# Hybrid decoder layer: sample states updated between the down projection's blocks, transposed decay sums in three bf16 parts, one exponential for four heads

### What is the reference?

```python
# x += W_out [ SSD heads | pooling groups ](RMSNorm(x) W_in);  x += ConvFFN(RMSNorm(x));  final RMSNorm
dt = jax.nn.softplus(dt_raw + dt_bias)                 # (b, T, 24)
a = -jnp.exp(a_log)
# ssd_scan, in chunks of 128 positions
acum = jnp.cumsum(dtc * a, axis=2)
diff = acum[:, :, :, None] - acum[:, :, None]
decay = jnp.exp(jnp.where(causal, diff, -jnp.inf))     # (b, chunk, l, s, head)
mix = cb[..., None] * decay * dtc[:, :, None]
y_diag = jnp.einsum('bclsgr,bcsgrp->bclgrp', mix, xc)
# one step of a sample:  h = exp(dt a) h + dt x B ;  y = h C    (24 heads x 64 x 64 for each sample row)
u = hn @ w_up                                          # 1024 -> 2 x 2816, then a width 3 conv
x = x + (jax.nn.silu(gate) * val) @ w_down
return y_prompt, y_sample, ssm_prompt, ssm_sample, ...
```

### Which lines change?

1. The update `h = dec h + dt x B` of the sample states and their store leave the mixer stage, which keeps the product with C and its sum. In the feed-forward stage the states are loaded again: 16 pieces for each of the first three tiles, five, five, six and none beside the four down blocks, in a ring of four buffers.
2. The sums of dt A are formed transposed, with f32 matmuls, head by head on the partitions, positive and negative with ln dt added; three bf16 parts are split off by ScalarE and VectorE. The decay of four heads becomes two matmuls of 512 columns and four of 128.
3. With the key's term added on TensorE there is one exponential of 128x512 for four heads.

```diff
@@ decay_mm
-            for h in range(4 * k, 4 * k + 4):
-                A = ps[:, 2 + k % 2, (h % 4) * 128:(h % 4 + 1) * 128]
-                e.matmul(A, bc(dtA16[t % 2][:, 0, hj:hj + 1], [128, 128]), tri16[:], start=True, stop=False)
-                e.matmul(A, bc(dtA16[t % 2][:, 1, hj:hj + 1], [128, 128]), tri16[:], start=False, stop=False)
-                m = e.matmul(A, identb[:], negtri[:], start=False, stop=True)
+            whole = ps[:, 2 + k % 2, :].rearrange("p (h t) -> p h t", h=4)
+            e.matmul(whole, identb[:], bc(negtri[:].unsqueeze(1), [128, 4, 128]), start=True, stop=False)
+            e.matmul(whole, part[t % 2][:, 2 + j, :], bc(pick[:, 4 * k:4 * k + 4].unsqueeze(2), [128, 4, 128]), ...)
+            for h in range(4 * k, 4 * k + 4):
+                m = e.matmul(ps[:, 2 + k % 2, ...], bc(pick[:, h:h + 1], [128, 128]), part[t % 2][:, j, :], ...)
@@ small_mm
-                e.matmul(ps[:, 7, 0:2 * H], tri[:], dtA[:])
-                e.matmul(ps[:, 7, 2 * H:4 * H], ones[:], dtA[:])
+                for a in range(2):
+                    e.matmul(ps[:, 6, 384 + ...], bc(tri[:, 127:128], [128, 128]) if a else tri[:], dtA4[:, :, 0, 0:H])
+                for j in range(2):
+                    A = dtA4[:, j].rearrange("p a h -> p (a h)")
+                    e.matmul(ps[:, 7, j * 128:(j + 1) * 128], A, tri[:])
+                    e.matmul(ps[:, 7, 256 + j * 128:384 + j * 128], A, ntri[:], start=True, stop=False)
+                    e.matmul(ps[:, 7, 256 + j * 128:384 + j * 128], lndt4[:, j]..., ident[:], start=False, stop=True)
@@ decay_exp (ScalarE)
-            for h in range(4 * k, 4 * k + 4):
-                m = e.activation(EM[...][:, h % 4, :], ps[:, 2 + k % 2, ...], AF.Exp, bias=nacum[t % 2][:, hj:hj + 1], scale=1.0)
+            e.activation(EM[(6 * c + k) % 4][:].rearrange("p h t -> p (h t)"), ps[:, 2 + k % 2, :], AF.Exp)
+        def acum_first(e, c):
+            e.activation(part[t % 2][:].rearrange("p a l -> p (a l)"), ps[:, 7, :], AF.Copy)
@@ dt_sums, acum_parts (VectorE)
+            e.tensor_tensor(rest[64:128], ps[64:128, 7, :]..., part[t % 2][64:128], ALU.subtract)
+            e.tensor_copy(part[t % 2][64:128], rest[64:128])
+            e.tensor_tensor(part[t % 2][96:128], rest[96:128], part[t % 2][96:128], ALU.subtract)
@@ state_step (VectorE, mixer stage)
-                e.scalar_tensor_tensor(Hs[i % 2], Hs[i % 2], dec_r[:, s:s + 1], Tb, ALU.mult, ALU.add)
@@ GpSimd, mixer stage
-                e.tensor_tensor(Tb, bc(dtx_r[:, s, rows]...), bc(B_r[:]...), ALU.mult)
@@ feed-forward stage
+    def updates(t, j):
+        first = 16 * t + (0, 5, 10, 16)[j]
+        return range(first, first + (5, 5, 6, 0)[j]) if t < LAST else range(0)
+        def update_load(e, i):
+            if i >= 4:
+                e.wait_ge(*h_st[i % 4].after(i - 4))
+            e.dma_start(out=Hf[:, i % 4, :], in_=ssm_in[...]).then_inc(*g_ld[i % 4].did(i))
+        def update_store(e, i):
+            e.wait_ge(*g_dve.after(i))
+            e.dma_start(out=ssm_out[...], in_=Hf[:, i % 4, :]).then_inc(*h_st[i % 4].did(i))
+        def update_rows(e, t, j):
+            for i in updates(t, j):
+                update_store(e, i)
+                if 2 <= i < NIT - 2:
+                    update_load(e, i + 2)
+        def update_state(e, i):
+            e.wait_ge(*g_ld[i % 4].after(i))
+            e.wait_ge(*g_pool.after(i))
+            e.scalar_tensor_tensor(Hf[:, i % 4, :], Hf[:, i % 4, :], dec_r[:, s:s + 1], Tf[:, i % 2, :], ALU.mult, ALU.add)
@@ SyncE, feed-forward stage, tile t
                 load_residual(e, t, 1)
+                if t == 0:
+                    for i in range(4):
+                        update_load(e, i)
                 for j in range(4):
                     if t < LAST and j + 2 < len(norm_blocks(t + 1)):
                         load_rows(e, t + 1, j + 2)
+                    update_rows(e, t, j)
                     store_rows(e, t, j)
                     if j < 2:
                         load_residual(e, t, j + 2)      # waits for the store of rows j, the same buffer
@@ GpSimd, feed-forward stage, after the 22 pairs of tile t
+                for j in range(4):
+                    for i in updates(t, j):
+                        update_term(e, i)
@@ VectorE, feed-forward stage, tile t
                     for j in range(4):
                         residual_rows(e, t, j)
                         hn_evict2(e, t + 1, j, 128)
                         if j:
                             final_rows(e, t, j - 1)
+                        for i in updates(t, j):
+                            update_state(e, i)
                     final_rows(e, t, 3)
```

More of the change, by code:

```diff
@@ L124, in build_pass @@
     tri = sb(st, "tri", [128, 128])
-    ones = sb(st, "ones", [128, 128])
     negtri = sb(st, "negtri", [128, 128], BF16)
-    tri16 = sb(st, "tri16", [128, 128], BF16)
+    pick = sb(st, "pick", [128, H], BF16)
     vecA = sb(st, "vecA", [128, 112])
@@ L134, in build_pass @@
     eps_t = sb(st, "eps_t", [128, 1])
+    dtx_r = sb(st, "dtx_r", [128, 3, P])
+    dec_r = sb(st, "dec_r", [128, 3])
+    B_r = sb(st, "B_r", [128, NST])
     n1w = vecA[:, 0:8]
@@ L176, in build_pass @@
     h_ld = [signal(f"h_ld{i}", 16) for i in range(2)]
-    h_st = [signal(f"h_st{i}", 16) for i in range(2)]
+    h_st = [signal(f"h_st{i}", 16) for i in range(4)]
+    g_ld = [signal(f"g_ld{i}", 16) for i in range(4)]
+    g_pool = signal("g_pool")
+    g_dve = signal("g_dve")
     h_pool = signal("h_pool")
@@ L339, in build_pass @@
     dt_tok = [sb(pst, f"dt_tok{i}", [128, 2 * H]) for i in range(2)]
-    lndt = [sb(pst, f"lndt{i}", [128, 2 * H]) for i in range(2)]
     sm = [sb(pst, f"sm{i}", [128, 3, 2 * H]) for i in range(2)]
-    nacum = [sb(pst, f"nacum{i}", [128, 2 * H]) for i in range(2)]
-    dtA = sb(pst, "dtA", [128, 2 * H])
-    dtA16 = [sb(pst, f"dtA16{i}", [128, 2, 2 * H], BF16) for i in range(2)]
+    dtA4 = sb(pst, "dtA4", [128, 2, 4, 32])
+    lndt4 = sb(pst, "lndt4", [128, 2, 4, 32])
+    ntri = sb(pst, "ntri", [128, 128])
+    part = [sb(pst, f"part{i}", [128, 4, 128], BF16) for i in range(2)]
     w2 = [sb(pst, f"w2{i}", [128, 2 * H]) for i in range(2)]
@@ L347, in build_pass @@
     xw = sb(pst, "xw", [128, SSDW], BF16)
+    rest = xw[:, 0:1024].bitcast(F32).rearrange("p (a l) -> p a l", a=4)
     CBsb = sb(pst, "CBsb", [128, 4, 128], BF16)
@@ L518, in decay_mm @@
             if k == 0:
-                wait(e, dt_dve, t, "lo")
+                wait(e, dt_dve, t, "parts")
                 wait(e, y_dve, c - 2, "ycat", 2)
@@ L526, in decay_mm @@
                 wait(e, ssd_act, c, "E", k - 2)
+            whole = ps[:, 2 + k % 2, :].rearrange("p (h t) -> p h t", h=4)
+            e.matmul(whole, identb[:], bc(negtri[:].unsqueeze(1), [128, 4, 128]), start=True, stop=False, skip_group_check=True)
+            e.matmul(whole, part[t % 2][:, 2 + j, :], bc(pick[:, 4 * k:4 * k + 4].unsqueeze(2), [128, 4, 128]),
+                     start=False, stop=False, skip_group_check=True)
             for h in range(4 * k, 4 * k + 4):
-                A = ps[:, 2 + k % 2, (h % 4) * 128:(h % 4 + 1) * 128]
-                hj = j * H + h
-                e.matmul(A, bc(dtA16[t % 2][:, 0, hj:hj + 1], [128, 128]), tri16[:], start=True, stop=False)
-                e.matmul(A, bc(dtA16[t % 2][:, 1, hj:hj + 1], [128, 128]), tri16[:], start=False, stop=False)
-                m = e.matmul(A, identb[:], negtri[:], start=False, stop=True)
+                m = e.matmul(ps[:, 2 + k % 2, (h % 4) * 128:(h % 4 + 1) * 128], bc(pick[:, h:h + 1], [128, 128]),
+                             part[t % 2][:, j, :], start=False, stop=h % 4 == 3, skip_group_check=True)
             m.then_inc(*ssd_mm.did(c, "decay", k))
@@ L665, in chan_transpose @@
                 wait(e, chan_dve, t, "Bz")
+                wait(e, dt_dve, t, "sums")
             else:
@@ L693, in small_mm @@
                 wait(e, dt_dve, t, "dtA")
-                e.matmul(ps[:, 7, 0:2 * H], tri[:], dtA[:])
-                e.matmul(ps[:, 7, 2 * H:4 * H], ones[:], dtA[:]).then_inc(*dt_mm.did(t, "acum"))
+                for a in range(2):
+                    e.matmul(ps[:, 6, 384 + 2 * a * H:384 + 2 * (a + 1) * H].rearrange("p (j h) -> p j h", j=2),
+                             bc(tri[:, 127:128], [128, 128]) if a else tri[:], dtA4[:, :, 0, 0:H])
+                for j in range(2):
+                    A = dtA4[:, j].rearrange("p a h -> p (a h)")
+                    e.matmul(ps[:, 7, j * 128:(j + 1) * 128], A, tri[:])
+                    e.matmul(ps[:, 7, 256 + j * 128:384 + j * 128], A, ntri[:], start=True, stop=False)
+                    m = e.matmul(ps[:, 7, 256 + j * 128:384 + j * 128], lndt4[:, j].rearrange("p a h -> p (a h)"), ident[:],
+                                 start=False, stop=True)
+                m.then_inc(*dt_mm.did(t, "acum"))
         def pool_proj(e, c, half):
@@ L916, in _ @@
             e.wait_ge(*const_made.total())
```

(88 more changed lines are left out.)

8 lines of the change are left out of this document (removed).

### What did one profiled run look like?

One profiled execution on the slowest core, in us unless ns is written; L12 is line 12 of the kernel. 1 busy time (PEld: TensorE's weight loads), 2 busy tenths in 40 slices (PEclk: granted clock), 3 DMA queues, 4 the chain that ended last, 5 costly groups with the idle time before them and its releaser, 6 DMA issues. The chain is left out here.

```text
span 1220.9 us, 30531 instructions; the slowest of 8 cores (1215.1 to 1220.9 us)
## 1 busy us (share of the span) xinstructions
PE 1074.2 (88%) x8161; PEld 646.3 (53%) x8243; DVE 887.7 (73%) x1719; ACT 844.6 (69%) x1865; POOL 414.2 (34%) x907
## 2 busy tenths in 40 slices
PE   2378779888899888989887889999999999989997
PEld 1365566666666666666665434444444444445554
DVE  1356788888888888888886439936993699348873
ACT  4078778777877878778786258846884688457742
POOL 4221533344334434433243048502640264013310
PEclk9779999999999999999999899999999999989999
DMA  9780292212212122122169859614001400220003
GB/s 184 111 120 9 51 171 85 83 54 96 71 53 80 68 82 71 58 78 73 61 126 179 159 141 160 112 69 140 1 1 70 138 1 2 69 96 37 2 13 122
DMA packets 55691, 100.68 MB, mean 82 GB/s; under 512 B 8065, under 2 KB 35641, under 8 KB 55412
## 3 DMA queue, kind: packets, MB, share of 16 engines
q0 software_dynamic: 20640, 30.07, 17.3%
q1 hardware_dynamic: 34022, 65.12, 16.2%
q10 hardware_dynamic: 862, 3.54, 1.0%
HBM read 104.09 MB, written 25.76 MB: 106 GB/s over the span
## 5 line engine op out<-in xcount | busy, mean ns | idle before, releaser
L2568 PE MATMUL ps<-hnA,WA 128*128 128x512 bf16 x1408 | 310.4, 381 | 6.3 <-DVE hnA L2308 3.9
L2301 DVE SCALAR_TENSOR_TENSOR A<-R,vecB,A 128x512 f32<-128x512 f32 x352 | 243.5, 747 | 34.4 <-ACT A L2465 27.9
L2568 PEld LDWEIGHTS ps<-hnA,WA 128*128 128x128 bf16 x1408 | 136.4, 98 | 169.5 <-issue 10.5
L1503 DVE SCALAR_TENSOR_TENSOR Acc<-Rst,vecA,Acc 128x256 f32<-128x256 f32 x384 | 172.2, 512 | 43.2 <-ACT Acc L1069 32.3
L497 PE MATMUL ps<-hnA,WA 128*128 128x256 bf16 x1280 | 172.0, 282 | 12.8 <-ACT Acc L1069 12.8
L2448 POOL COPY halo<-R 128x2 f32<-128x2 f32 x176 | 83.6, 475 | 283.2 <-ACT R L2464 277.8
L2360 PE MATMUL ps<-w_dn_sb,actT 128*128 128x512 bf16 x688 | 152.2, 379 | 2.4 <-DVE actT L2292 1.5
L497 PEld LDWEIGHTS ps<-hnA,WA 128*128 128x128 bf16 x1280 | 124.5, 101 | 40.6 <-issue 18.2
L2464 ACT ACTIVATE R<-ps 128x512 f32<-128x512 f32 x176 | 105.3, 598 | 54.0 <-PE ps L2568 40.9
L2465 ACT ACTIVATE A<-ps,vecB 128x512 f32<-128x512 f32 x176 | 136.2, 774 | 0.0
L1879 POOL COPY Rst<-halo 128x3 f32<-128x3 f32 x128 | 31.9, 251 | 278.3 <-DVE Acc L1503 261.9
(11 more groups left out here) (270 smaller groups left out, 1914.9 us busy)
## 6 DMA issues: line engine op xcount, KB each, us to landing
WA<-w_up POOLq DMA_DIRECT2D x10, 1024.0 KB, 23.3
xres<-x_p SPq DMA_DIRECT2D x16, 512.0 KB, 4.9
x2s<-xres SPq DMA_DIRECT2D x16, 512.0 KB, 2.8
WA<-x2s SPq DMA_DIRECT2D x16, 512.0 KB, 4.2
y_p<-WA SPq DMA_DIRECT2D x16, 512.0 KB, 3.2
xin<-x_p SPq DMA_DIRECT2D x13, 512.0 KB, 4.0
Hs<-st_ssm SPq DMA_DIRECT2D x48, 128.0 KB, 2.1
ssm_s<-Hs SPq DMA_DIRECT2D x48, 128.0 KB, 1.8
```

What stands on the lines that cost most here:

```text
L1503: e.scalar_tensor_tensor(Acc[n % 6], Rst[n % 4][:, k:k + T1], cw(k, CONV_ORDER[n % 16]), Acc[n % 6], ALU.mult, ALU.add).then_inc(*conv_dve ...
L2301: e.scalar_tensor_tensor(At(half, fc), Rt(half, fc)[:, k:k + T2], fw(k, cc), At(half, fc), ALU.mult, ALU.add).then_inc(*up_dve.did(t, fc, ...
L2568: m = e.matmul(ps[:, 2 * half + fc % 2, :].rearrange("p (a b) -> p a b", a=2), w_up_of(kc, cc), hnA[:, :, kc, :], start=kc == 0, stop=kc == 7)
```

### What were the times without the change?

| what | value |
| --- | --- |
| time, median of 3 | 1225.64 us (1225.29 to 1229.19) |
| the profiled execution's own time | 1222.45 us |
| its span, slowest core (core 6) | 1220.9 us |
| busy: PE / DVE / ACT / POOL | 1074.2 / 887.7 / 844.6 / 414.2 us |
| DVE, residual sum, 128x512 f32 from PSUM (L2317) | 690 ns each |
| DVE, hnA from PSUM, 128x512 (L2308) | 681 ns each |
| ACT, copy of one bank of PSUM, 128x512 f32 (L2464) | 598 ns each |
| PE, f32 matmul of 128x128 (L620) | 275 ns each |
| state piece, 128 KB, load / store, issue to landing | 2.1 / 1.8 us |
| GpSimd, dt x B of one piece (L1932, 60 to 630 us) | 694 ns each |

### What was predicted before the run?

TensorE was taken to have 72 us open in the mixer stage, partly waiting for ScalarE and VectorE, and no slack in the feed-forward stage. 1225.6 - 22 + 30 gave about 1234 us, range 1208 to 1252.

### What happened to the run time?

Slower: a run takes 1.9% more time than it did.

The changed kernel takes 1249.28 us, median of four, against 1225.47 us: ratio 1.0187, 95% interval [1.0156, 1.0218], 23.8 us slower. (One execution of the four, at 1403.02 us, is in the median and not in the ratio.) The profiled execution has a span of 1247.5 us, against 1220.9 us before.

The account below looks back on a forecast made before the run.

Parts of the forecast that it names:

- the size of a tile's loss: Feed-forward stage: the next tile's up projection starts 9 to 11 us later, for three tiles, about 30 us lost.
- 823.59 to 829: First tile's down blocks: the residual sum of block 2 moves from 823.59 to about 829, behind late state pieces.
- The third group: Updates behind block 3's residual load: two more round trips on SyncE's queue, about 5 us again.
- The queue order: Feed-forward stage: SyncE's queue decides; state transfers stand behind block 2's residual load, which waits until 819.88 for a store.
- The mixer's gain: Mixer stage: TensorE's 72 open microseconds fall to about 40, 22 us gained net.
- 50 us of ScalarE's time: Mixer stage: one exponential over a bank takes about 0.6 us, not 1.15 us per four heads, freeing about 50 us.

Follow-up runs that it names:

- the decay part alone: Transposed sums in three parts and one exponential for four heads, sample states left in the mixer stage, against the kernel before: 1227.32 us, ratio 1.0025.

### Why was the prediction right in direction and wrong in size?

The forecast was 1234 us, the sum of 22 us gained in the mixer stage and 30 us lost in the feed-forward stage, with a range of 1208 to 1252. Measured: 1249.3 against 1225.5 us, 23.8 us slower; in the traces 17.7 us gained and 44.4 us lost. The time lies in the range, but the forecast change of 8 us is only a third of the measured one.

**The main cause: VectorE waits for state pieces that aren't at hand.** A group of five or six updates stands in VectorE's fixed order between a down block's row work and the next residual sum, has two pieces loaded at its start, and loads the others two ahead. VectorE waited 79.6 us for them, and TensorE stood 15.3 and 16.2 us idle before the second and third tiles, where it had stood 1.3 and 2.6 us. With the move of the states alone the kernel took 1249.2 us (ratio 1.0216); with seven buffers, loads five ahead and groups of six, five and five, and otherwise all of the change, it took 1219.5 us (ratio 0.9960), and the three tiles lost 9.6 us in place of 44.2 us. The forecast named this mechanism.

**The step that failed: the size of a tile's loss.** The forecast put it at 9 to 11 us, about 5 us for each of the second and third groups of updates between the down blocks, 30 us for three tiles. The tiles lost 14.8, 16.6 and 12.8 us, 44.2 us. Most of the error lies in the second group. It made the residual sum of block 2 8.5, 10.2 and 7.0 us late in the three tiles, 25.7 us in all, where the forecast's 823.59 to 829 is 5.4 us a tile. The term that was too small is the time until the group's third piece, the first that isn't at hand, can be used: the forecast had its load go out near 821 and land 4 us later. In the first tile it went out 1.2 us later than that (804.30, or 822.2 on the scale of the kernel before) and was used 5.9 us after its issue; in the second and third tiles it took 7.7 and 5.1 us, each time behind a residual load and a row load of 512 KB each. The 3.9 us from there to the residual sum were as forecast. The third group was nearly right: it added 7.0, 4.2 and 6.1 us, and its third piece was used 4.3, 3.8 and 3.8 us after its issue. In the first two tiles only the residual load went out just ahead of it, in the third the row load too, and it was not slower for that; why the second group's third piece took longer than that is open.

**A term that the forecast didn't have.** Behind each long gap TensorE ran for a while at its lower clock, 0.84 and 0.87 of full speed over the next 15 us. The up projection that followed took 78.4 and 77.9 us in place of 76.2 us, 3.8 us for the two tiles. Some 2.6 us came back, as the next tile's up projection followed the late residual sum of block 3 more closely than before.

**The queue order was overrated.** The forecast said that SyncE's queue decides, since state loads stand behind a residual load that waits for a store. With the state pieces issued from ScalarE instead, the kernel still took 1244.5 us, VectorE still waited 73.1 us for pieces, and its wait for the third piece of the second group only fell from 9.6 to 4.1 us. Loads from either queue share the DMA with the row loads (6.8 us from issue to use beside them, 2.4 us from issue to landing at the median). How much of the rest is ScalarE's own order in that kernel was not parted. But the kernel with seven buffers left every load on SyncE's queue and VectorE had no wait for a piece: being too few pieces ahead was the larger part.

**The mixer's gain was near its size and credited to the wrong work.** The forecast had 22 us; 17.7 us were measured. It argued them first from 50 us of ScalarE's time. The move of the states alone brought 17.6 us of it (32.5 us of VectorE and 33 us of GpSimd leave the stage) and the decay part alone cost 2.7 us. ScalarE's saving is real: with one exponential for four heads and the key's term left out the kernel gained 7.6 us (ratio 0.9929). The way in which the change puts the key's term back takes that away. It was foreseen that the transposed f32 sums add about 1.2 us of TensorE a tile, 10 us in all; in the trace the group took 1.79 us in place of 0.38 us, 1.4 us a tile. That makes about 11 us in the eight tiles of the mixer stage, near the 10.2 us between the starts of the feed-forward stage of these two kernels, 709.5 and 719.7 us (9.2 us at the median of the cores), but it wasn't tried by itself. The other candidate, TensorE's wait of 14.3 us for VectorE's last steps on the three parts, was tried: with these steps ahead of the conv steps the wait went and the time stayed (1227.2 us, against 1227.3 us with the decay part alone).

### What carries over to other kernels?

Work that is put into the slack of an in-order engine must have its data at hand when its turn comes: count the pieces in flight against the pieces in one group, not against the engine's mean load. Price a transfer by the landings seen beside like traffic, and leave a margin: here the same load was used 3.8 to 7.7 us after its issue, against a median landing of 2.5 us. And when two things are changed at once, a gain in a stage says nothing on which of them made it; here the part that took some 50 us off ScalarE gave nothing, as long as it put its own work on TensorE and VectorE.

### What did the runs show of the hardware that was not expected?

- State loads and stores of 128 KB took from 1.7 to 16.3 us from issue to landing in the changed kernel, 2.5 us at the median. The four longest, 15.2 to 16.3 us, are the loads issued at the start of the feed-forward stage, which nothing waits for. Behind a residual load and a row load of 512 KB each, the third piece of the second group was used 5.1 to 7.7 us after its issue, and on a queue of its own a piece was used up to 6.8 us after its issue. The third piece of the third tile's third group stood behind the same two loads and was used after 3.8 us.
- VectorE's update of 128x256 f32 took the same at the median in either place, 482 ns in the mixer stage and 484 ns between the down blocks. The means differ, 677 and 547 ns, by the long ones among the 48: 17 of 0.77 to 1.37 us in the mixer stage of the kernel before, 9 of 0.75 to 0.89 us between the down blocks. What stretched them was not looked into.
- A f32 matmul of 128x128 leaves two records of 275 ns each, and six of them took 1.35 us, 0.22 us each.
- A gap of 15 to 16 us on TensorE was followed by 15 us at a granted clock of 0.84 to 0.87, gaps of 3.7 and 4.2 us (with seven buffers) by 0.89 and 0.91, and gaps of 1.3 and 2.6 us before by 1.00. The up projection behind the gaps of 3.7 and 4.2 us still took 77.7 and 77.3 us in place of 76.2 us, against 78.4 and 77.9 us behind the long ones.
